# Five down-projections: three of four output pairs as seven half-width products per block

## What was changed

Output pairs 0 to 2 of each down-projection are computed by blocks of 2 x 2 tiles: two weight tiles in depth by two output tiles, and the tokens in two halves of 128. Each such block takes seven products of 128 x 128 by 128 x 128 in place of eight, with operands that are sums of tiles. VectorE makes four sums of the values once for each layer (`value_sums`, three parts) and four sums of the weights for each of nine slabs (`weight_sums`, two buffers), and puts the outputs together from seven PSUM regions (`seven_out`). Pair 3 is computed as before from slabs of 11 tiles (`gemm_last`). The weights are laid out so that three slabs of 4, 4 and 3 blocks make a pair; one of the four weight operands of each block is stored in place of a tile. The ring of modulation tiles has 8 buffers in place of 16, since the sums of the values lie in `B[:, 32:54]`. With fewer slabs the ring's parity at the experts changes; the order of two expert buffers follows it.

```diff
-ADA_DEEP = 16
+ADA_DEEP = 8
...
+    "hg_in": (16, 16), "hg_o": (4, 16), "ff_up": (KF, 16), "ff_down": (9, 16), "ff_last": (4, KF // 2),
...
+PAIRS = KF // 2
+PAIR_PARTS = [(0, 4), (4, 8), (8, PAIRS)]
...
+            def gemm_seven(sec, tile_wait):
+
+                g0 = first_slab[sec]
+                for m in range(3):
+                    x, y = ps[4 + 2 * (m % 2)], ps[5 + 2 * (m % 2)]
+                    if m == 2:
+                        pe.wait_ge(free_dve, before[sec]["dve"] + 1)
+                    for part, (lo, hi) in enumerate(PAIR_PARTS):
+                        g = g0 + 3 * m + part
+                        slab_wait(g)
+                        w, sums = seven_w(g), seven_s[(3 * m + part) % 2]
+                        jobs = [(x, 0, w, 0, lambda k: A4[:, k, 0, 0, :]), (x, 1, w, 1, lambda k: A4[:, k, 1, 0, :]),
+                                (y, 0, w, 3, lambda k: seven_t[:, 3, k, :]), (y, 2, sums, 0, lambda k: seven_t[:, 0, k, :]),
+                                (x, 3, sums, 1, lambda k: seven_t[:, 1, k, :]),
+                                (y, 1, sums, 2, lambda k: seven_t[:, 2, k, :]),
+                                (x, 2, sums, 3, lambda k: A4[:, k, 1, 1, :])]
+                        for n, (bank, at, stationary, kind, moving) in enumerate(jobs):
+                            if n == 2 and m == 0:
+                                values_summed.wait(pe)
+                            elif n == 3:
+                                weights_summed.wait(pe)
+                            for k in range(lo, hi):
+                                if m == 0 and n < 2:
+                                    tile_wait(2 * k + n)
+                                last = mm(bank[:, at * P:(at + 1) * P], stationary[:, kind, k - lo, :], moving(k),
+                                          start=(n in (0, 2) and k == 0), stop=(n in (6, 5) and k == PAIRS - 1))
+                        last.then_inc(slab_done, 1)
...
             def ffn(i):
                 gemm(("ff_up", i))
-                gemm_deep(("ff_down", i), A, KF, 2, lambda k: g_ready.wait(pe))
+                gemm_seven(("ff_down", i), lambda k: g_ready.wait(pe))
+                gemm_last(("ff_last", i), A, before[("ff_down", i)]["dve"] + 2)
...
+            def value_sums(part, made):
+
+                lo, hi = PAIR_PARTS[part]
+                made(2 * hi)
+                a, t = A4[:, lo:hi], seven_t[:, :, lo:hi, :]
+                tt(t[:, 0], a[:, :, 0, 1, :], a[:, :, 0, 0, :], ALU.subtract)
+                step(tt(t[:, 2], a[:, :, 1, 1, :], a[:, :, 0, 1, :], ALU.subtract))
+                step(tt(t[:, 1], a[:, :, 1, 1, :], t[:, 0], ALU.subtract))
+                tt(t[:, 3], a[:, :, 1, 0, :], t[:, 1], ALU.subtract).then_inc(values_summed.tick(), 1)
+
+            def weight_sums(sec, n):
+
+                lo, hi = PAIR_PARTS[n % 3]
+                g = first_slab[sec] + n
+                if n > 1:
+                    dve.wait_ge(slab_done, g - 1)
+                dve.wait_ge(w_ready[g % RING], 16 * (g // RING))
+                w, sums = seven_w(g)[:, :, 0:hi - lo, :], seven_s[n % 2][:, :, 0:hi - lo, :]
+                tt(sums[:, 2], w[:, 0], w[:, 2], ALU.subtract)
+                step(tt(sums[:, 0], w[:, 2], w[:, 3], ALU.add))
+                step(tt(sums[:, 1], sums[:, 0], w[:, 0], ALU.subtract))
+                tt(sums[:, 3], w[:, 1], sums[:, 1], ALU.subtract).then_inc(weights_summed.tick(), 1)
+
+            def seven_out(m):
+
+                x, y = ps[4 + 2 * (m % 2)], ps[5 + 2 * (m % 2)]
...
+                step(nc.vector.tensor_copy(one, x[:, 0:P]))
+                tt(o[:, 0:P], one, x[:, P:2 * P], ALU.add)
+                step(tt(u, one, x[:, 3 * P:4 * P], ALU.add))
...
+                tt(o[:, P:2 * P], uu[:, P:2 * P], x[:, 2 * P:3 * P], ALU.add)
...
-                    dve.wait_ge(slab_done, g0 + per_bank * (m + 1))
-                    add(m, 2 * m, 2, ps[m] if per_bank == 1 else ps[4 + m % 2]).then_inc(free_dve, 1)
+                    dve.wait_ge(slab_done, ends[m])
+                    bank = ps[m] if per_bank == 1 else ps[4 + m % 2]
+                    add(m, 2 * m, 2, seven_out(m) if seven else bank).then_inc(free_dve, 1)
...
                 for m in range(KF):
                     one(m)
                     if i + 1 < DEPTH and 0 < m < KF - 1:
                         ada_next(n + 2 * m - 2)
                         ada_next(n + 2 * m - 1)
+                    if m in (8, 16):
+                        value_sums(m // 8 - 1, made)
+                    elif m == KF - 2:
+                        weight_sums(("ff_down", i), 0)
                 silu_done.skip(dve, KF)
+                value_sums(2, made)
 
                 def between(m):
 
+                    sums = ((1, 2, 3, 4), (5, 6, 7), (8,), ())[m]
+                    for k in sums:
+                        if i + 1 < DEPTH and m < 2 and k == sums[-1]:
+                            for t in range(n + 40 + 4 * m, n + 44 + 4 * m):
+                                ada_next(t)
+                            if m == 1:
+                                ada_bias(n, n + ADA_TILES)
+                        weight_sums(("ff_down", i), k)
```

More of the change, by code:

```diff
@@ L72 @@
     "mla_a": (3, 16), "mla_qb": (2, 16), "mla_kvb": (1, 16), "mla_o": (4, 16),
-    "hg_in": (16, 16), "hg_o": (4, 16), "ff_up": (KF, 16), "ff_down": (16, KF // 2),
-    "hy_in": (11, 16), "hy_out": (4, 16), "sw_up": (KF, 16), "sw_down": (16, KF // 2),
+    "hg_in": (16, 16), "hg_o": (4, 16), "ff_up": (KF, 16), "ff_down": (9, 16), "ff_last": (4, KF // 2),
+    "hy_in": (11, 16), "hy_out": (4, 16), "sw_up": (KF, 16), "sw_down": (9, 16), "sw_last": (4, KF // 2),
 }
@@ L136, in program_order @@
         elif kind == "ffn":
-            out += [("ff_up", i), ("ff_down", i)]
+            out += [("ff_up", i), ("ff_down", i), ("ff_last", i)]
         elif kind == "hybrid":
@@ L140, in program_order @@
         elif kind == "swiglu":
-            out += [("sw_up", 0), ("sw_down", 0)]
+            out += [("sw_up", 0), ("sw_down", 0), ("sw_last", 0)]
     return out
@@ L329, in build @@
         act_conv = sem("act_conv")
+        weights_summed = Count(sem("weights_summed"))
+        values_summed = Count(sem("values_summed"))
         conv_step = sem("conv_step")
@@ L416, in build @@
         ring_flat = ring[:, :, :].rearrange("p a t -> p (a t)")
+        last_out = first_slab[("hy_out", 1)]
+        pair_free = [max((b - last_out) % RING for b in (2 * q, 2 * q + 1)) + 1 for q in range(2)]
+        ring_order = sorted(range(2), key=lambda q: pair_free[q])
         slot_of = [flat_a[:, KE * P:KE * P + SLOT], HT[:, :, :].rearrange("p a t -> p (a t)"),
                    B[:, 48:64, :].rearrange("p a t -> p (a t)"), B[:, 32:48, :].rearrange("p a t -> p (a t)"),
-                   ring_flat[:, SLOT:2 * SLOT], ring_flat[:, 0:SLOT], UW[:, 0:SLOT]]
+                   ring_flat[:, ring_order[0] * SLOT:(ring_order[0] + 1) * SLOT],
+                   ring_flat[:, ring_order[1] * SLOT:(ring_order[1] + 1) * SLOT], UW[:, 0:SLOT]]
         squared = [B[:, 4 + 2 * m:6 + 2 * m, :] if m < 2 else B[:, 24 + 2 * m:26 + 2 * m, :] for m in range(4)]
@@ L422, in build, with seven_w @@
         hidden = [flat_c[:, 4 * TOK + u * TOK:4 * TOK + (u + 1) * TOK] for u in range(4)]
+        seven_t = B[:, 32:54, :].rearrange("p a t -> p (a t)").rearrange("p (n k c) -> p n k c", n=4, c=P)
+        seven_s = [b.rearrange("p (n k c) -> p n k c", n=4, c=P)
+                   for b in (A[:, 22:30, :].rearrange("p a t -> p (a t)"), flat_c)]
+        A4 = A[:, 0:KF, :].rearrange("p (k j) (t c) -> p k j t c", j=2, t=2)
+        def seven_w(g):
+            return ring[:, g % RING, :].rearrange("p (n k c) -> p n k c", n=4, c=P)
         counts = ExpertCounts()
@@ L474, in bank_uses @@
             who = {"gm_in": "act", "mla_a": "act", "mla_qb": "act", "mla_kvb": "act", "hg_in": "act"}.get(name, "dve")
-            banks = {"gm_out": 4, "ff_down": 4, "sw_down": 4, "mla_qb": 8}.get(name, n)
+            banks = {"gm_out": 4, "ff_down": 3, "ff_last": 1, "sw_down": 3, "sw_last": 1, "mla_qb": 8}.get(name, n)
             return banks, who
@@ L549, in _ @@
                       .then_inc(w_ready[g % RING], 16)
-            last_out = first_slab[("hy_out", 1)]
-            assert last_out % RING == 2
             def slots(r, c, e):
@@ L565, in slots @@
                     elif at + j == 4:
-                        sp.wait_ge(slab_done, last_out + 2)
+                        sp.wait_ge(slab_done, last_out + pair_free[ring_order[0]])
                     elif at + j == 5:
@@ new lines, in gemm_last @@
+            def gemm_last(sec, src, before_banks):
+                g0 = first_slab[sec]
+                pe.wait_ge(free_dve, before_banks)
+                for j in range(2):
+                    for part in range(2):
+                        g = g0 + 2 * j + part
+                        slab_wait(g)
+                        for k in range(PAIRS):
```

(74 more changed lines are left out.)

## What the kernel has to compute

```python
def conv_ffn(h, w_up, conv_w, conv_b, w_down):
    a = h @ w_up
    ...
    gate, val = jnp.split(y, 2, axis=-1)
    return (jax.nn.silu(gate) * val) @ w_down

def swiglu(h, w_gate, w_up, w_down):
    return (jax.nn.silu(h @ w_gate) * (h @ w_up)) @ w_down
```

## Where the time went without the edit

| what | value |
| --- | --- |
| median of three runs | 2880.84 us (2879.03 to 2883.51) |
| profiled execution, its own time | 2880.76 us |
| its span in the trace | 2879.0 us, granted TensorE clock 0.997 |
| TensorE busy (PE) | 2803.5 us (97%) |
| weight loads (PEld), overlapping PE | 2136.7 us (74%) |
| VectorE busy (DVE) | 1014.5 us (35%) |
| chain that ended last, by engine | PE 86%, DMA 10%, DVE 3% |
| PE of the deep products (L715): records, busy, idle before | 2272, 491.5 us, 0.0 us |
| slab loads `ring<-w_ff_down` | 64 of 704 KB, 4.1 us to landing |

### Its profile

How to read it: one execution, slowest core, us unless ns; L and a number is a source line. 1 busy time by engine, 2 the same in 40 slices (tenths; PEclk the granted TensorE clock), 3 DMA queues, 4 the chain that set the end, 5 groups by cost and what they waited for, 6 DMA issues and landing times.

```text
span 2879.0 us, 46011 instructions
## 1 busy us (share of the span) xinstructions
PE 2803.5 (97%) x19806; PEld 2136.7 (74%) x19806; DVE 1014.5 (35%) x2319; ACT 423.0 (15%) x862; POOL 92.8 (3%) x180
## 2 busy tenths in 40 slices
PE   8999999999999999999999999999999999998987
PEld 7888888888898888888888888888535324742534
DVE  4656634664464662223324720046410101010011
ACT  2112103220223220111211200012000100010000
POOL 0111000210001100000000000000000000000000
PEclk9999999999999999999999999999999999999999
DMA  9779643884424965444444344444999999999996
GB/s 360 281 288 349 221 163 113 353 293 140 167 103 159 360 237 179 147 144 148 148 142 157 115 156 147 140 162 154 377 427 426 426 426 426 408 426 427 426 426 264
DMA packets 99024, 749.32 MB, mean 260 GB/s; under 512 B 10656, under 2 KB 12192, under 8 KB 49440
## 3 DMA queue, kind: packets, MB, share of 16 engines
q1 hardware_dynamic: 73504, 654.44, 57.9%
q0 software_dynamic: 25344, 92.29, 8.8%
HBM read 745.64 MB, written 1.05 MB: 259 GB/s over the span
## 4 chain that ended last, share of the span: by engine, by line
PE 86%; DMA 10%; DVE 3%; ACT 0%; issue 0%; SPq 0%; DVEq 0%; ACTq 0%
PE ps L638 29%; PE ps L715 17%; PE ps L1312 12%; PE ps L1342 6%; PE ps L1057 4%; PE ps L826 3%; DMA B<-w_moe_up 3%; PE ps L668 2%; DMA UW<-w_moe_up 2%; DMA UW<-w_moe_down 2%; PE ps L734 2%; PE ps L1182 2%; PE ps L980 2%; PE ps L648 1%; PE ps L814 1%; DMA ring<-w_moe_down 1%
## 5 line engine op out<-in xcount | busy, mean ns | idle before, releaser
L638 PE MATMUL ps<-HT,ring 128*128 128x256 f32 x3840 | 831.4, 379 | 0.0
L638 PEld LDWEIGHTS ps<-HT,ring 128*128 128x128 f32 x3840 | 729.0, 190 | 99.6 <-issue 1.0
L715 PE MATMUL ps<-A,ring 128*128 128x256 f32 x2272 | 491.5, 379 | 0.0
L715 PEld LDWEIGHTS ps<-A,ring 128*128 128x128 f32 x2272 | 431.7, 190 | 58.7
L2112 DVE SCALAR_TENSOR_TENSOR C<-ps,vec,C 128x255 f32<-128x255 f32 (+1 forms) x336 | 146.6, 478 | 201.7 <-ACT C L1501 198.8
L1976 DVE SCALAR_TENSOR_TENSOR B<-B,cact 128x1024 f32<-128x1024 f32 x160 | 188.8, 1220 | 7.9 <-DMA B<-w_ada 7.8
L2640 DVE TENSOR_TENSOR C<-C,ps 128x256 f32<-128x256 f32 (+1 forms) x80 | 30.8, 388 | 371.6 <-ACT C L1760 371.6
L1057 PE MATMUL ps<-HT,ring 128*128 128x256 f32 x640 | 143.8, 380 | 0.0
L1859 DVE SCALAR_TENSOR_TENSOR X<-ps,gcol,X 128x256 f32<-128x256 f32 x64 | 28.8, 481 | 307.0 <-PE ps L715 273.0
L1057 PEld LDWEIGHTS ps<-HT,ring 128*128 128x128 f32 x640 | 120.2, 190 | 16.8 <-issue 1.2
L1501 ACT ACTIVATE C<-ps,vec 128x256 f32<-128x256 f32 x168 | 85.6, 559 | 292.5 <-PE ps L638 289.9
(11 more groups left out here) (470 smaller groups left out, 2742.6 us busy)
## 6 DMA issues: line engine op xcount, KB each, us to landing
ring<-w_ff_up SPq DMA_DIRECT2D x88, 1024.0 KB, 8.0
B<-w_ada POOLq DMA_DIRECT2D x144, 512.0 KB, 9.0
B<-w_moe_up SPq DMA_DIRECT2D x32, 2048.0 KB, 24.4
ring<-w_moe_up SPq DMA_DIRECT2D x32, 2048.0 KB, 25.0
ring<-w_ff_down SPq DMA_DIRECT2D x64, 704.0 KB, 4.1
A<-w_moe_up SPq DMA_DIRECT2D x16, 2048.0 KB, 25.0
HT<-w_moe_up SPq DMA_DIRECT2D x16, 2048.0 KB, 26.4
UW<-w_moe_up SPq DMA_DIRECT2D x16, 2048.0 KB, 25.0
```

What stands on the lines that cost most here:

```text
L638: last = mm(bank[:, j * n:(j + 1) * n], ring[:, slot, k * 256 + j * P:k * 256 + j * P + P], src[:, k, :], start=(k == 0), stop=(k == KD - 1))
L715: last = mm(bank, ring[:, g % RING, k * P:(k + 1) * P], src[:, kk, :], start=(kk == 0), stop=(kk == kt - 1))
```

## Expected

The prediction took TensorE to bound the stretch, with VectorE waiting for its deep products. It summed 2880.8 - 27.6 (fewer products) + 10 (the join) = 2863 us, 8 in 10 between 2852 and 2874.

## Timing with the edit

New time over old: 0.9918, so faster.

The changed kernel takes 2857.04 us (median of four runs, 2856.14 to 2857.86) against 2880.94 us for the kernel before (also four runs); the ratio is 0.9918, 95% interval 0.9906 to 0.993. That is 23.9 us less.

The account below looks back on a forecast made before the run.

Parts of the forecast that it names:

- The price of half width: Deep products of pairs 0 to 2: a 128-column record costs 111.6 ns, a 256-column one 216 ns; weight loads hinder little.
- The gain of the products: Pairs 0 to 2 of each down-projection: 57.1 us become 51.5 us, 5.5 us less per layer, 27.6 us in all.
- The sums on VectorE: Beside the down-projections: a slab's four sums take 2.8 us, within TensorE's 6.2 us; only the join costs, 10 us.
- the join: Down-projection start: second slab's sums ready about 10 us in, wanted at 8; 2 us lost per layer, 10 in all.
- VectorE falling behind later in the layer: Rival: four slabs per layer wait 2.8 us each, a layer gains 5.7 us, kernel ends at 2909 us; slower 0.07.
- The smaller ring and the experts: After the down-projections: the experts start earlier by what is saved; the prediction gave the ring no term.

## Afterwards

### Why the prediction was right, and the step that was mis-sized

The main cause of the gain: TensorE sets the pace of the five down-projections, and seven of eight products at an almost unchanged price per column make them shorter. Their sum went from 379.88 to 355.59 us, 24.3 us, and the first expert product starts 24.5 us earlier; the kernel became 23.9 us faster. With an eighth product put back into each block the down-projections took 389.79 us and the kernel 2889.9 us, slower than before.

- The price of half width. The prediction took 111.6 ns for a record of 128 columns from groups of 32 records, against 216 ns for 256 columns. With the kernel before cut into half-width products and nothing else, a down-projection of 528 such records took 77.95 us in place of 75.97: 1.98 us more, where the prediction's rates give 1.9. This step was right. A record of 256 columns takes 216 ns at a granted clock of 0.997 of 2.4 GHz, 2.02 clock cycles for each column, so by estimate a record makes about two passes over its columns. The Trainium skill bears on this in "TensorE: Matmul & The Clock Gate", section "Back-to-back issue gap": for 128 columns it states about 81 ns as the sustained spacing in a stream of weight load and matmul pairs, and about 56 ns as the isolated gap, without the weight load. An estimate with that page's first figure and two passes is 162 ns for a half-width record, which would make three pairs of a layer 74.8 us in place of 57 and the kernel slower; with its second it is 112 ns. The runs disagree with the first estimate and agree with the second: 111.6 ns.
- The gain of the products. Seven half-width products in place of eight were predicted to save 27.6 us in the five layers, without the cost of the sums. With the sums of values and weights left out, and seven products of plain tiles in each block, the five down-projections took 352.93 us, 26.95 us less than before: the 7.37 us for 33 products of 223.2 ns in a layer, less the 1.98 us of half width, makes 5.39 us, five times. This step was right too.
- The sums on VectorE. This is the mis-sized term. The prediction saw one short place, the join, where the down-projection starts while the last gated tile is still being made: the second slab's weight sums would be ready about 10 us after the first product and TensorE would want them at 8, so it counted 2 us lost in each of five layers, 10 us in all. Measured, it is 2.66 us, the difference between the five down-projections with the sums (355.59 us) and without (352.93 us). The three layers that also multiply modulation weights lose 0.84 us each, of which the trace marks 0.58 us as idle; the fourth loses 0.14 us, the gated unit nothing. The prediction had the place right and both ends of the race off. The fence is the changed kernel's timeline, all engines, at the end of the first up-projection:

```profile
346.41 0.69 DVE L1928 TENSOR_TENSOR A<-ring 128x512 f32<-128x512 f32 x1
...
347.09 1.95 PE L759 MATMUL ps<-A,ring 128*128 128x128 f32 x16
...
349.06 1.77 DVE L2217 SCALAR_TENSOR_TENSOR C<-ps,vec,C 128x255 f32<-128x255 f32 x4
...
351.39 0.43 DVE L2225 TENSOR_TENSOR A<-C 128x256 f32<-128x256 f32 x1 [0.55 <-ACT C L1564]
351.85 0.56 DVE L1915 TENSOR_TENSOR B<-A 128x384 f32<-128x384 f32 x1
...
353.97 0.68 DVE L1928 TENSOR_TENSOR C<-ring 128x512 f32<-128x512 f32 x1
...
356.02 0.69 DVE L1931 TENSOR_TENSOR C<-ring,C 128x512 f32<-128x512 f32 x1
...
356.76 2.94 PE L759 MATMUL ps<-B,C 128*128 128x128 f32 x24 [0.58 <-DVE C L1931]
```

VectorE's queue runs in the order foretold: first weight sums, last gated tile at 351.8 us, last value sums, second slab's sums ready at 356.7 us. That is 9.6 us after the first product, since the first weight sums delay the last gated tile by 0.4 us (it is ready 4.7 us after the first product, 4.4 us before the change) and not by 0.7. TensorE wants the sums later than predicted: the wait in `gemm_seven` stands ahead of the fourth job of a slab, so it comes after 28 and 12 products, 40 x 223.2 ns = 8.9 us; 8 us would be 28 and 8 products, the wait ahead of the third job. And the two microseconds were counted for all five layers alike. In the layer without modulation tiles VectorE starts the first weight sums 3.0 us ahead of the first product, not 0.7 us, and the second slab's sums are ready 8.9 us after it.

- VectorE falling behind later in the layer, which the prediction named as the strongest way to a slower kernel: it did not. After the join the timeline of the first down-projection has no wait at all, though VectorE's queue there holds sums, eight modulation tiles, output sums and residuals.
- The smaller ring and the experts. The kernel before with only its ring of modulation tiles cut from 16 to 8 buffers took 2881.16 us against 2879.81 us, ratio 1.0002, interval 0.9992 to 1.0011: no part of the gain is seen there. The experts were predicted to start earlier by what is saved. From the first expert product to the end of the trace the kernel before took 834.1 us and the changed one 833.6 us: what was saved ahead of the experts is passed on whole.

So the down-projections changed by -26.95 + 2.66 = -24.3 us, where the prediction's sum is -27.6 + 10 = -17.6. The total of 2857.04 us is 6 us under the forecast of 2863 and stayed in its range, 2852 to 2874, because that range is wider than the error: even with no cost of the sums the forecast would be 2880.8 - 27.6 = 2853.2 us, which also lies in it.

### What to carry to other kernels

Where TensorE has no idle time and another engine does, trading one product in eight for sums on the idle engine pays the part that half-width products leave: here 7.4 us less 2.0 us in each layer, less 2.66 us in all for the waits at the join. VectorE's busy time within one down-projection went from 26.0 of 76.0 us to 54.7 of 71.4 us. Read the price of the narrower product from any group of that shape in the trace before, from start to next start and not from a record's own length; a group of 32 gave the rate of 528. Do not carry that price on to still narrower products: eight records of a single column, each with 128 x 128 weights, took 101 ns each in the trace of the changed kernel, against 111.6 ns for 128 columns. For the cost of the other engine's work, find the very job that waits for it, and count the time to that job: the rest of the queue is free as long as it stays ahead.

### What the runs showed that was not expected

Leaving out the sums of values and weights changed the work of a later stage: with other values the experts' loop made one pass more, from 16 to 18 transfers of `w_moe_up` into `UW`, and the time from the first expert product to the end of the trace was 937 us (2953.8 - 2016.85) in place of 834. In such a kernel a run with other values can only be compared up to the stage that depends on them.

Two quite different programs, the kernel before with its three pairs in half-width products and the changed one with an eighth product put back into each block, took 77.95 us for a down-projection to within 0.01 us: whether an operand comes from a slab, from a sum made in place or from a strided half of a tile made no difference that the trace shows.
